# Gate and up products of the feed-forward: two tiles done plainly and ten pairs by seven products, in place of four and nine

**Profiler page.** One profiled execution on the slowest core, in us unless ns is written; L12 is line 12 of the kernel. 1 busy time (PEld: TensorE's weight loads), 2 busy tenths in 40 slices (PEclk: granted clock), 3 DMA queues, 4 the chain that ended last, 5 costly groups with the idle time before them and its releaser, 6 DMA issues.

```text
span 1771.0 us, 34560 instructions
## 1 busy us (share of the span) xinstructions
PE 1695.1 (96%) x13209; PEld 1522.6 (86%) x13209; DVE 972.6 (55%) x1889; ACT 722.3 (41%) x1481; POOL 307.7 (17%) x637
## 2 busy tenths in 40 slices
PE   7999999799897999999998999999999999999998
PEld 6999999676565878888886889999999999998886
DVE  4534342224355666767665568766666655465544
ACT  5201100222233778677776651233333333353342
POOL 3000005510503435353531000000000000000000
PEclk9999999899998999999999999999999999999999
DMA  5885756744999303030201233222222223964452
GB/s 143 237 190 155 239 172 119 233 118 172 310 337 275 94 11 99 1 109 1 97 2 57 93 110 117 73 85 73 73 76 94 73 73 113 407 192 147 142 152 75
DMA packets 144085, 236.28 MB, mean 133 GB/s; under 512 B 24297, under 2 KB 91288, under 8 KB 143858
## 3 DMA queue, kind: packets, MB, share of 16 engines
q1 hardware_dynamic: 110114, 159.36, 28.4%
q0 software_dynamic: 18480, 60.01, 11.1%
q10 hardware_dynamic: 15328, 14.72, 3.6%
HBM read 186.70 MB, written 51.49 MB: 134 GB/s over the span
## 4 chain that ended last, share of the span: by engine, by line
PE 83%; DVE 6%; DMA 4%; ACT 2%; issue 2%; SPq 2%; ACTq 1%; POOL 0%; DVEq 0%
PE psum L202 18%; PE psum L204 18%; PE psum L203 18%; PE psum L2135 5%; PE psum L2108 5%; PE psum L1195 4%; PE psum L2099 4%; PE psum L2100 2%; PE psum L1216 2%; DMA down_ring<-in_w_ffn_down 2%; SPq L377 1%; DMA fox_ring<-in_cache_fox_kv 1%; PE psum L1258 1%; PE psum L2143 1%; PE psum L557 1%
## 5 line engine op out<-in xcount | busy, mean ns | idle before, releaser
L202 PE MATMUL psum<-x_hi,w_hi 128*128 128x352 f32 x528 | 173.5, 329 | 0.0
L204 PE MATMUL psum<-x_hi,w_lo 128*128 128x352 f32 x528 | 170.5, 323 | 0.0
L203 PE MATMUL psum<-x_lo,w_hi 128*128 128x352 f32 x528 | 170.3, 323 | 0.0
L202 PE MATMUL psum<-hf_hi,op_hi 128*128 128x264 f32 x576 | 163.5, 284 | 0.6 <-DVE silu L3462 0.6
L204 PE MATMUL psum<-hf_hi,op_lo 128*128 128x264 f32 x576 | 163.5, 284 | 0.0
L203 PE MATMUL psum<-hf_lo,op_hi 128*128 128x264 f32 x576 | 163.3, 284 | 0.0
L2188 ACT ACTIVATE probs<-psum,neg_max 128x640 f32<-128x640 f32 (+7 forms) x192 | 139.9, 729 | 18.3 <-DVE neg_max L2346 9.0
L3472 DVE TENSOR_TENSOR down_lo<-down_ring,down_hi 128x1024 fp32r<-128x1024 f32 x66 | 80.8, 1225 | 113.1 <-ACT down_hi L3245 112.9
L2108 PE MATMUL psum<-ident,probs 128*128 128x128 f32 x848 | 129.1, 277 | 4.0 <-ACT probs L2188 2.5
L2198 ACT COPY probsT<-psum 128x512 f32<-128x512 f32 (+3 forms) x240 | 111.1, 485 | 52.9 <-PE psum L2108 51.5
L3245 ACT CAST down_hi<-down_ring 128x1024 fp32r<-128x1024 f32 x66 | 69.3, 1051 | 141.4 <-PE psum L204 104.5
(11 more groups left out here) (474 smaller groups left out, 4361.0 us busy)
## 6 DMA issues: line engine op xcount, KB each, us to landing
down_ring<-in_w_ffn_down SPq DMA_DIRECT2D x66, 512.0 KB, 3.8
fox_ring<-in_cache_fox_kv SPq DMA_DIRECT2D x128, 256.0 KB, 5.5
zT<-z_stage SPq DMA_DIRECT2D x22, 528.0 KB, 4.1
w_ring<-in_w_in POOLq DMA_DIRECT2D x22, 512.0 KB, 5.4
raw<-in_w_ffn_gate SPq DMA_DIRECT2D x9, 1024.0 KB, 7.9
raw<-in_w_ffn_up SPq DMA_DIRECT2D x9, 1024.0 KB, 5.4
h_dram<-stage POOLq DMA_DIRECT2D x8, 1056.0 KB, 6.0
nsa_page<-in_cache_nsa_kv POOLq DMA_DIRECT2D x64, 128.0 KB, 6.6
```

Source lines behind the costliest of these rows:

```text
L202: nc.tensor.matmul(dst, w_hi, x_hi, start=start, stop=False, skip_group_check=onto)
L203: nc.tensor.matmul(dst, w_hi, x_lo, start=False, stop=False, skip_group_check=onto)
L204: return nc.tensor.matmul(dst, w_lo, x_hi, start=False, stop=stop, skip_group_check=onto)
```

**Old kernel.**

| what | value |
|---|---|
| time, median of 3 runs | 1775.71 us |
| the profiled execution's own time | 1772.71 us |
| span of the trace | 1771.0 us |
| PE busy | 1695.1 us (96%) |
| DVE busy | 972.6 us (55%) |
| ACT busy | 722.3 us (41%) |
| share of PE in the chain that ended last | 83% |

**Reference program.**

```python
D_MODEL = 1024
D_FF = -(-8 * D_MODEL // (3 * 256)) * 256      # 2816 = 22 tiles of 128
...
def finish_layer(x, o_n, o_f, g_n, g_f, w_o, g_post_mix, g_pre_ffn, g_post_ffn, w_gate, w_up, w_down):
    mixed = jnp.concatenate([rms_norm(o_n, g_n), rms_norm(o_f, g_f)], axis=-1) @ w_o
    x = x + rms_norm(mixed, g_post_mix)
    hf = rms_norm(x, g_pre_ffn)
    ffn = (jax.nn.silu(hf @ w_gate) * (hf @ w_up)) @ w_down
    return x + rms_norm(ffn, g_post_ffn)
```

**Change tried.**

`SINGLE` falls from 4 to 2, and with it `PAIRS_OF_TILES` rises from 9 to 10 and `MATRICES` from 18 to 20. Tiles 2 and 3 are computed as a pair instead of one by one. All loops and all semaphore counts follow from these constants.

```diff
 FFN_BASE = 20320
-SINGLE = 4
+SINGLE = 2
 PAIRS_OF_TILES = (FT - SINGLE) // 2
 MATRICES = 2 * PAIRS_OF_TILES
```

**Outcome.** Slower: a run takes 0.62% more time than it did.

The changed kernel took 1784.56 us (median of 7 runs, 1780.9 to 1791.55), and the kernel before 1775.19 us in the same series (7 runs, 1773.4 to 1777.33). The ratio is 1.0062, 95% interval 1.005 to 1.0073: slower by 9.4 us by the medians, by 11 us (9 to 13) by the ratio. The profiled execution took 1780.9 us, the shortest of the seven, with a span of 1779.2 us against 1771.0.

What follows compares the result with a forecast made beforehand. The prediction took TensorE to bound this stage, with VectorE's exposed preparation making it wait. The swap's gain and that wait came to +10.8 us, plus 1 us for the clock: 1787 us forecast, range 1783.5 to 1791.5.

Steps and rivals of the forecast that it cites:

- The worth of the swap: On TensorE, two plain tiles take 45.78 us and a pair 40.79 us, so the swap alone gives back 4.99 us.
- VectorE's queue ahead of the last plain gating: On VectorE, third activation sum (11.45 us) and first two matrices' weights (14.02 us) precede tile 1's gating; TensorE idles most of 15.7 us.
- 41.74 us were kept whole: From last plain gating to first pair's end: 41.74 us as before, paced partly by VectorE and ScalarE, ending at 1151.57.
- The up to 1.5 us that the product already done might give back: In the first pair, TensorE can run one of seven products before tile 1's gating, which can give back up to 1.5 us.
- held by that gating: At the first pair, TensorE can run the first of seven products, then waits for tile 1's gating on VectorE at 1109.83.
- The clock: TensorE's granted clock might fall in the long wait; half speed over the next product or two would add 1 to 3 us.
- the 1 us that was counted for it: Of the 1 to 3 us that a lowered TensorE clock after the wait would add, 1 us is counted.
- The sum: From plain tiles to last pair: the tenth pair ends at 1518.68, where the ninth ended at 1507.92 before; +10.8 us.
- The way to the other side: VectorE's preparation hides behind tile 1, TensorE never waits, 4.99 us gained: 1770.7 us; faster by over 0.2% given 0.03.

**Why the prediction was right, and where it was off.**

The main cause first. Two plain tiles fewer means two plain tiles less to hide VectorE's work behind. VectorE must make the activation sums and the first two matrices' weight sums before TensorE can enter the pairs. With four plain tiles this lay under TensorE's work. With two, the gating of the last plain tile came 38.98 us after that of the first (1107.85 - 1068.87), where one plain tile on TensorE accounts for 23.34 us (1094.08 - 1070.74 before): 15.64 us exposed, against 4.99 us gained by the swap. The traced stretch grew by 10.62 us, and 15.64 - 4.99 is 10.65. (The stretch runs from the gating of the first plain tile to the last gating of the last pair.) Cutting 6.2 us from that VectorE work brought the time from 1784.56 to 1778.3 us and the stretch down by 6.16 us; cutting it until TensorE waited only 1.7 us in the first pair, in place of 12.3, brought the kernel to 1769.59 us, below the 1775.02 us of the kernel before beside it.

Point by point:

- The worth of the swap was put at 4.99 us (45.78 us for two plain tiles, 40.79 for a pair). Right: with six plain tiles and eight pairs, so one swap the other way from four and nine, with everything hidden, the stretch grew by 5.00 us and the time by 4.8.
- VectorE's queue ahead of the last plain gating was put together from durations of the kernel before: 11.45 us for the third activation sum, 14.02 us for the weights. Right: 1093.93 - 1082.48 = 11.45 and 1107.85 - 1093.93 = 13.92 us. The Trainium skill, "VectorE: DVE Perf Modes", in its section on the errata gives an fp32 tensor_tensor (N + 151) / 0.96 ns; at 2112 elements that is an estimate of 2.36 us, and the trace agrees with 2.36.
- From the last plain gating to the end of the first pair 41.74 us were kept whole, as paced partly by VectorE and ScalarE. Right: 1149.57 - 1107.85 = 41.72. The up to 1.5 us that the product already done might give back were not given back, since the first pair's seventh product waits for a sum in VectorE's queue: it started 18.18 us after the last plain gating before and 18.16 us after.
- The prediction had TensorE held by that gating. The gating was the second of two waits (2.67 us, behind 9.34 us ahead of the first product), and it is not what holds the end. With it moved 5 us ahead in VectorE's queue the stretch did not shrink but grew by 0.67 us: TensorE got on with its products and then stood 3.8 us ahead of the fifth, since what that one needs hangs on VectorE's later work. The length of the queue counts, not the gating's place in it.
- The clock was half right. It does fall: behind the wait of 9.34 us the rows show matmuls of 264 columns starting 220 ns apart, in place of 121, and a granted clock of 0.57 over that product. That is the lower level of 1.2 GHz. The Trainium skill, "TensorE: Matmul & The Clock Gate", Part 1, says that the array runs at 1.2 GHz by default and that activity releases it to 2.4, with N / 1.2 ns from start to start while it is cold; for 264 columns that is an estimate of 220 ns, and the trace agrees. But the 1 us that was counted for it is the step that failed, as far as the traces show. With TensorE kept at full clock by matmuls of no use, the stretch was 447.82 us against 447.78. The slow products fitted under VectorE's queue, because TensorE did not set the pace there. With the gating moved ahead TensorE did set it ahead of the seventh product, and there the lowered clock cost some 0.75 us.
- The sum came to +10.8 us in that stretch, and 10.62 were measured. With the 1 us for the clock and the kernel before at 1775.71 us, 1787 us was forecast and 1784.56 measured, inside 1783.5 to 1791.5. Of the 2.4 us between, about 0.5 lies in the kernel before (1775.19 us by its seven runs), and what the clock and the product already done were counted for did not show. The rest is within the scatter: the changed kernel's 7 runs spread over 10.7 us. That the median came this near is in part luck.
- The way to the other side, that VectorE reaches its work early enough, needed some 16 us less on VectorE. It did not come about, but its mechanism is real: with so much cut away, and the gating put ahead of the second matrix's sums, that the last plain tile was gated 25.96 us after the first, in place of 38.98, the kernel was 5.4 us faster than before.

What stays open: the changed kernel's runs were granted a mean clock of 0.981 to 0.984, those with TensorE kept busy 0.987 to 0.988, and the median of the latter was 1.8 us lower, in another series of 4 runs. The traced execution of the changed kernel is the shortest of its seven (0.984), and the longest, 1791.55 us, had 0.981. The kernel before scatters in the same way (0.988 at 1769.19 us, 0.981 at 1778.55), so this need not come from the change. In a single execution the clock may thus cost some of the time; the traces do not show it.

**What to carry to other kernels.**

A cheaper form of a product often has a preparation that the first iterations of the plain form pay for by hiding it. Before trading plain iterations for cheap ones, add up what the helper engine must do before the first cheap one, and set it against what is left to hide it: here VectorE's queue took 34.6 us (from 1073.28 to 1107.85 us, with 2.03 us of waiting for ScalarE) against the 18.9 us that TensorE still had to do on its last plain tile (to 1092.17 us). Moving one operation within that queue does not help where the operations behind it are waited for as well; shortening the queue pays one for one. And a lowered TensorE clock is a cost only where TensorE sets the pace at that moment.

**What the runs showed of the hardware.**

- A second and shorter wait was followed by a low clock again. In the changed kernel the clock had come back at the end of the first product (its last matmuls started 120 ns apart), TensorE was idle for 2.67 us, and then 15 more matmuls started 220 ns apart, under a granted clock of 0.54.
- The clock can fall after TensorE has restarted. In the kernel with the earlier gating, after an idle time of 3.81 us, the matmuls started 0.19, 0.13, 0.12 and 0.18 us apart and only then 0.22 us apart, with a granted clock of 0.59 over 3.3 us (start and end, length; busy us of TensorE, weight loads, VectorE, ScalarE, GpSimd; granted clock, DMA share, GB/s):

```profile
1117.00:1120.70 3.70, 0.00 (x0) 0.00 (x0) 1.97 (x3) 1.70 (x4) 0.00 (x0) 1.00 0.25 103
1120.70:1124.00 3.30, 3.20 (x16) 3.23 (x17) 1.46 (x1) 3.30 (x4) 0.00 (x0) 0.59 0.00 0
```

- At full clock, each matmul takes about 11 to 12 ns beyond its columns at 2.4 GHz, at both widths: 159 ns for 352 columns (22.89 us / 144), 121 ns for 264 (40.79 us / 336). The Trainium skill, "TensorE: Matmul & The Clock Gate", in its section on 56 ns against 53.3, has 2.5 ns beyond the columns for back-to-back matmuls; by that a swap would be worth an estimate of 5.2 us. The trace differs on the single matmul and decides: 5.0 us.
